# Smaller squares in gated linear attention, 32-row tiles in the delta rule's state steps, four column groups in compression

**Profile.** One profiled execution on the slowest core, in us unless ns is written; L12 is line 12 of the kernel. 1 busy time (PEld: TensorE's weight loads), 2 busy tenths in 40 slices (PEclk: granted clock), 3 DMA queues, 4 the chain that ended last, 5 costly groups with the idle time before them and its releaser, 6 DMA issues.

```text
span 1964.3 us, 35428 instructions
## 1 busy us (share of the span) xinstructions
PE 1890.3 (96%) x14000; PEld 1647.3 (84%) x14000; DVE 1474.6 (75%) x2676; ACT 1120.8 (57%) x2091; POOL 352.2 (18%) x335
## 2 busy tenths in 40 slices
PE   7999999999999999989999999899999998889998
PEld 6888887988888888879888998578888986678887
DVE  7976785788768866877876678777765888777665
ACT  5554566565546555665655464666554564756554
POOL 3521000522112211003321001001221120002212
PEclk9999999999999999999999999899999999999999
DMA  7556543365566655414655643034655451235552
GB/s 266 193 177 197 175 140 116 110 193 192 174 193 194 192 176 183 161 38 135 213 185 178 193 150 116 27 131 155 200 179 177 131 184 37 108 103 182 186 181 84
DMA packets 88725, 309.52 MB, mean 158 GB/s; under 512 B 9840, under 2 KB 11632, under 8 KB 88176
## 3 DMA queue, kind: packets, MB, share of 16 engines
q1 hardware_dynamic: 88272, 305.03, 48.0%
q10 hardware_dynamic: 288, 2.23, 0.3%
HBM read 306.17 MB, written 1.05 MB: 156 GB/s over the span
## 4 chain that ended last, share of the span: by engine, by line
PE 84%; DVE 7%; ACT 5%; issue 1%; POOL 1%; DMA 1%; SPq 0%; ACTq 0%; DVEq 0%; POOLq 0%
PE ps L174 83%; ACT scratch L188 3%; DVE scratch L199 2%; PE ps L179 1%; DVE w_lo L199 1%; POOL rows L199 1%; ACT scratch L225 1%; DMA ring<-in_w 1%; DVE scratch L211 1%; ACT w_hi L188 1%; DVE stats L216 1%; DVE scratch L205 1%; DVE scratch L226 0%; DVE x L199 0%; DVE scratch L235 0%
## 5 line engine op out<-in xcount | busy, mean ns | idle before, releaser
L199 DVE TENSOR_TENSOR w_lo<-ring,w_hi 128x1024 fp32r<-128x1024 f32 (+3 forms) x573 | 696.0, 1223 | 302.9 <-ACT w_hi L188 300.0
L174 PE MATMUL ps<-h,w_hi 128*128 128x512 f32 (+1 forms) x2912 | 894.9, 368 | 18.4 <-DVE w_lo L199 9.3
L188 ACT ACTIVATE w_hi<-ring 128x1024 fp32r<-128x1024 f32 (+3 forms) x573 | 586.4, 1030 | 476.3 <-PE ps L174 465.0
L174 PE MATMUL ps<-h,w_lo 128*128 128x256 f32 x2512 | 705.8, 281 | 0.0
L174 PEld LDWEIGHTS ps<-h,w_hi 128*128 128x128 f32 x2912 | 524.7, 190 | 118.5 <-issue 19.1
L174 PEld LDWEIGHTS ps<-h,w_lo 128*128 128x128 f32 x2512 | 478.0, 190 | 0.0
L174 PE MATMUL ps<-f,w_hi 128*128 128x512 f32 (+1 forms) x1444 | 418.1, 356 | 1.0 <-DVE f L199 1.0
L174 PE MATMUL ps<-f,w_lo 128*128 128x256 f32 x1184 | 331.1, 280 | 0.0
L174 PEld LDWEIGHTS ps<-f,w_hi 128*128 128x128 f32 x1444 | 254.5, 189 | 43.6 <-issue 1.6
L199 POOL TENSOR_TENSOR f<-f_work,f 128x256 fp32r<-128x256 f32 x132 | 176.6, 1338 | 583.5 <-ACT f L188 583.4
L174 PEld LDWEIGHTS ps<-f,w_lo 128*128 128x128 f32 x1184 | 223.7, 189 | 0.1
(11 more groups left out here) (157 smaller groups left out, 1905.9 us busy)
## 6 DMA issues: line engine op xcount, KB each, us to landing
ring<-in_w SPq DMA_DIRECT2D x518, 512.0 KB, 4.2
ring<-in_w SPq DMA_DIRECT2D x48, 384.0 KB, 3.8
ring<-in_w SPq DMA_DIRECT2D x16, 396.0 KB, 3.4
ring<-in_w SPq DMA_DIRECT2D x8, 256.0 KB, 4.2
stage_consts<-in_ctwo ACTq DMA_DIRECT2D x1, 1122.0 KB, 5.0
stage_consts<-in_cthree ACTq DMA_DIRECT2D x1, 1059.0 KB, 4.9
x<-in_x SPq DMA_DIRECT2D x4, 256.0 KB, 5.5
scratch<-in_m SPq DMA_DIRECT2D x1, 1024.0 KB, 9.2
```

The source lines that it names most:

```text
L174: return self.e.matmul(out, lhsT, rhs, start=start, stop=stop, skip_group_check=free)
L188: return self.e.activation(out, x, func, **k)
L199: return self.e.tensor_tensor(out, a, b, op)
```

**Starting point.**

- measured time: 1965.23 us (1960.14 to 1967.24)
- profiled execution: 1966.17 us, span 1964.3 us
- TensorE matmul busy: 1890.3 us (96%), 14000 instructions
- TensorE weight load busy: 1647.3 us (84%)
- VectorE busy: 1474.6 us (75%)
- ScalarE busy: 1120.8 us (57%)
- chain that ended last: PE 84%, DVE 7%, ACT 5%, DMA 1%
- TensorE busy in 1220:1240, 1240:1260, 1260:1280 (b0): 15.94, 15.91, 16.84 us of 20; granted clock 0.91, 0.83, 1.00
- TensorE busy in 1640:1660, 1660:1680, 1680:1700 (b1): 14.89, 15.62, 18.19 us of 20; granted clock 1.00, 0.83, 1.00

**Task.**

```python
# gated linear attention (4 heads of 64), per chunk
b = jnp.cumsum(ai, axis=2)
diff = b[:, :, :, None, :] - b[:, :, None, :, :]
decay = jnp.exp(jnp.where(causal, diff, -jnp.inf))
scores = jnp.einsum('bhtk,bhsk,bhtsk->bhts', qi, ki, decay)
intra = jnp.einsum('bhts,bhsv->bhtv', scores, vi)
...
# delta rule (4 heads of 64), per token
sa = jnp.einsum('bhvk,bhk->bhv', state, a_t)
state = (state * w_t[:, :, None, :] + sa[..., None] * b_t[:, :, None, :]
         + v_t[..., None] * k_t[:, :, None, :])
y = jnp.einsum('bhvk,bhk->bhv', state, r_t)
...
# compression of keys and values: blocks of 32 tokens, 15 blocks, 2 groups
flat = blocks.transpose(0, 1, 3, 2, 4).reshape(B, nc, G, NSA_CMP_BLOCK * hd)
return jax.nn.gelu(flat @ w1) @ w2
```

**Modification.** In gated linear attention the levels of 32 tokens and more stay as they are (two of seven). The other five are computed only in the four 32x32 squares on the diagonal, four small matmuls for each one of before, and merged in a 32-column tile; after the last level that tile is spread into the full one with one more masked merge for each half. In the delta rule the masked copies by chunk go; the state products become matmuls over 32 rows, one for each chunk, and one copy takes the place of the separate ones for Pt and Q. In compression even and odd products go to two column groups each, and VectorE adds the two parts. The order strings are kept, with one letter fewer where two pieces became one.

```diff
--- before.py
+++ after.py
@@ -41,28 +41,28 @@
 WEAVE = {
     "b0": (
-        "rrrrrkkghhtmkrrrrghgghkrhnlthtrtshsrlhhhrhrhlsrhhrrhshhhshsrsrhhsrhhrhsnnrsrnrnsnrnurvsrruusrvsruvnrvurv"
-        "rnrunrrrnrvrmkurvrnuurrvvruvnrvuvunmmmmmmmmmmmmmmmmmmmmmmmmmmmmmmmmmmmmmm",
+        "rrrrrkkghhtmkrrrrghgghkrhnlthtrtshsrlhhhrhrhlsrhhrrhshhhshsrsrhhsrhhrhsnnrsrnrnsnrnurvsrruusrvsruvnrvurvr"
+        "nrunrrnrvrmkurvrnuurrvvruvnrvuvunmmmmmmmmmmmmmmmmmmmmmmmmmmmmmmmmmmmmm",
...
@@ -2345,6 +2345,7 @@
 
 
 HALVES = (64, 32, 16, 8, 4, 2, 1)
+SMALL = 2
 OVER = 9744
 GN = 20240
 
@@ -2426,7 +2427,6 @@
         self.A2 = self.Td = self.M["A8"]
         self.TAV, self.TA, self.AV = (K.area(at + 4096 + o, w) for o, w in ((0, 512), (0, 256), (256, 256)))
         self.G = G.rearrange("p (k t) -> p k t", k=2)
-        self.Bm, self.Vm, self.TUm = (K.area(at + 1024 * i, 1024, c=4, n=256) for i in (0, 1, 3))
 
 
 class Block2:
@@ -2453,13 +2453,13 @@
         self.lw, self.aa, self.kn, self.kp, self.Bt, self.Kt = (two(OVER + 4617 + 512 * i) for i in range(6))
         self.r, self.k, self.v = (self.MX[:, 2 * i:2 * i + 2, :] for i in range(3))
         self.by_block = [DeltaBlock(K, OVER + 4608 * i, K.rows[:, 256 * i:256 * i + 256]) for i in range(2)]
-        self.Pt, self.Q = (K.area(1024 * i, 1024, k=2, c=4, v=128) for i in range(2))
+        self.PQ = K.area(0, 2048, n=2, k=2, c=4, v=128)
+        self.Pt, self.Q = self.PQ[:, 0], self.PQ[:, 1]
         self.St = K.area(OVER + 9216, 1280, k=2, c=5, v=128)
         self.msk = {n: K.const(a, lambda I, a=a: block_mask(*a), 128, area) for n, a in (("Rb", (32, "incl")), ("Rk", (32, "incl")))}
         self.msk.update({n: K.const(("chunk", *a), lambda I, a=a: by_chunks(block_mask(*a)), 32, area) for n, a in
                          (("N8", (8, "up")), ("A8", (8, "low")), ("Ao16", (16, "join")), ("Ao32", (32, "join")), ("Ak", (32, "up")))})
         self.i32 = K.const("i32", lambda I: by_chunks(np.eye(128)), 32, area)
-        self.c32 = K.const("c32", lambda I: (np.arange(128)[:, None] // 32 == np.arange(4)[None, :]), 4, area)
         self.m32 = K.const("m32", lambda I: np.broadcast_to((np.arange(256) % 32 != 0)[None, :], (128, 256)), 256, area)
         self.c20 = K.const("c20", lambda I: np.full((128, 1), 10 * math.log(2.0)), 1, area)
         self.mu = K.const("mu", lambda I: mix_gain(I, l), 9, area)
@@ -2483,7 +2483,11 @@
         self.P = [K.area(G + 7168 + 512 * i, 512, h=4, t=128) for i in range(2)]
         self.Px = K.area(G + 8192, 512, h=4, t=128)
         self.alr = self.PR[:, 8, 1:257]
-        self.halves = {2 * h: K.const(("right", h), lambda I, h=h: block_mask(2 * h, "right"), 128, area) for h in HALVES}
+        self.halves = {2 * h: K.const(("right", h), lambda I, h=h: block_mask(2 * h, "right"), 128, area) for h in HALVES[:SMALL]}
+        self.halves.update({2 * h: K.const(("right", h), lambda I, h=h: by_chunks(block_mask(2 * h, "right")), 32, area)
+                            for h in HALVES[SMALL:]})
+        self.within = K.const("within", lambda I: block_mask(32, "up"), 128, area)
+        self.Ps = [K.R[:, 128 * i:128 * i + 128].rearrange("p (h t) -> p h t", h=4) for i in range(2)]
         self.ba = K.col(("gla_b", l), lambda I: I["gla_b_a_2"][l], 256, area)
         self.gln = [K.col(("gl" + n, l), lambda I, n=n: I["gla_ln_" + n + "_2"][l], 256, area) for n in "wb"]
 
@@ -2530,7 +2534,7 @@
 
     def block_of(self, what, i):
 
-        return self.by_block[i if what == "rG" else i[0] if what in ("rm", "ri", "ru", "rP", "rS", "rY") else 0]
+        return self.by_block[i if what in ("rG", "rP") else i[0] if what in ("rm", "ri", "ru", "rS", "rY") else 0]
 
     def chains(self):
         some = lambda n, m: [(n, i) for i in range(m)]
@@ -2539,7 +2543,7 @@
                             + [("ru", (tb, n)) for n in range(2)])
         r += inner(0)
         for tb in range(2):
-            r += ([("rG", tb)] + [("rP", (tb, j)) for j in range(2)] + [("rS", (tb, c)) for c in range(4)]
+            r += ([("rG", tb), ("rP", tb)] + [("rS", (tb, c)) for c in range(4)]
                   + [("rY", (tb, j)) for j in range(2)])
         return {"r": r + some("rO", 2), "s": inner(1), "k": some("rkk", 3) + some("rbon", 2), "t": [("rtm", i) for i in (3, 0, 1, 2)],
                 "g": some("gp", 3) + [("gl", 0)], "h": some("ga", 3) + [("gt", 0), ("gd", 0), ("gx", 0), ("gx", 1)]
@@ -2861,27 +2865,25 @@
             ins = e.mm(b[64 * p:64 * p + 64, 128 * j:128 * j + 128], V.TA[:, c], M["Rb"][:, h, :], True, True)
         ins.then_inc(*e.up("summed", (s, "rG", i)))
     elif what == "rP":
-        tb, j = i
-        b = K.bank(e, RB, (s, "rP", tb, j))
-        e.wait_ge(*K.at("masked", (s, tb, "B")))
-        for p in range(2):
-            c = head_cols(2 * p + j)
-            ins = e.mm(b[64 * p:64 * p + 64, 0:256], V.TA[:, c], V.Bm[:, :, c], True, True)
-        ins.then_inc(*e.up("summed", (s, "rP", tb, j)))
-        b = K.bank(e, RB, (s, "rQ", tb, j))
-        e.wait_ge(*K.at("masked", (s, tb, "U")))
-        for m in (1, 2):
+        tb = i
+        b = [K.bank(e, RB, (s, "rP", tb, c)) for c in range(4)]
+        e.wait_ge(*K.at("evicted", (s, "ru", tb, 1)))
+        for m in (3, 1, 2):
             e.wait_ge(*K.at("evicted", (s, "rtm", m)))
-        for x, y in ((T.Btm, V.TUm), (T.Ktm, V.Vm)):
-            for p in range(2):
-                c = head_cols(2 * p + j)
-                ins = e.mm(b[64 * p:64 * p + 64, 0:256], x[:, tb, c], y[:, :, c], x is T.Btm, x is T.Ktm, free=True)
-        ins.then_inc(*e.up("summed", (s, "rQ", tb, j)))
+        for j in range(2):
+            for n, (x, y) in enumerate(((V.TA, T.Btm[:, tb, :]), (T.Btm[:, tb, :], V.AV), (T.Ktm[:, tb, :], T.Vtm[:, tb, :]))):
+                for p in range(2):
+                    h = head_cols(2 * p + j)
+                    for c in range(4):
+                        r = chunk_rows(c)
+                        o = (128 if n else 0) + 64 * j
+                        ins = e.mm(b[c][half_rows(p), o:o + 64], x[r, h], y[r, h], n < 2, n != 1, free=True)
+                        if (n, j, p) == (2, 1, 1):
+                            ins.then_inc(*e.up("summed", (s, "rP", tb, c)))
     elif what == "rS":
         tb, c = i
         b = K.bank(e, RB, (s, "rS", tb, c))
-        for j in range(2):
-            e.wait_ge(*K.at("decay", (s, tb, j)))
+        e.wait_ge(*K.at("decay", (s, tb, c)))
         if c:
             e.wait_ge(*K.at("evicted", (s, "rS", tb, c - 1)))
         else:
@@ -2906,13 +2908,6 @@
         ins.then_inc(*e.up("summed", (s, "rY", tb, j)))
     elif what == "rO":
         pe_head_ln(e, K, T, RB, (s, "r"), i, T.YT, T.rsq, [K.at("evicted", (s, "rY", tb, j)) for tb in range(2) for j in range(2)])
-
-
-def by_chunk(e, T, out, x):
-
-    for c in range(4):
-        ins = e.act(out[:, c, :], x, ACT.Copy, scale=T.c32[:, c:c + 1])
-    return ins
 
 
 def act_delta(e, K, T, what, i):
@@ -2976,28 +2971,18 @@
         name = (s, "ru") + i
         e.wait_ge(*K.at("summed", name))
         e.cp(V.TAV, K.psum(name)[:, :]).then_inc(*e.up("evicted", name))
-    elif what == "ru":
-        tb = i[0]
-        e.wait_ge(*K.at("evicted", (s, "rtm", 1)))
-        e.wait_ge(*K.at("summed", (s, "ri", tb, (6, "r7"))))
-        by_chunk(e, T, V.Bm, T.Btm[:, tb, :]).then_inc(*e.up("masked", (s, tb, "B")))
-        e.wait_ge(*K.at("evicted", (s, "rtm", 3)))
-        by_chunk(e, T, V.Vm, T.Vtm[:, tb, :])
-    elif what == "rG":
-        e.wait_ge(*K.at("evicted", (s, "ru", i, 1)))
-        by_chunk(e, T, V.TUm, V.AV).then_inc(*e.up("masked", (s, i, "U")))
     elif what == "rP":
-        tb, j = i
-        for n, dst in (("rP", T.Pt), ("rQ", T.Q)):
-            e.wait_ge(*K.at("summed", (s, n, tb, j)))
-            e.wait_ge(*K.at("zeroed", (s, "r")))
-            if tb:
-                e.wait_ge(*K.at("evicted", (s, "rS", 0, 3)))
-            b3 = K.psum((s, n, tb, j))[:, 0:256].rearrange("p (c v) -> p c v", c=4)
+        tb = i
+        e.wait_ge(*K.at("zeroed", (s, "r")))
+        if tb:
+            e.wait_ge(*K.at("evicted", (s, "rS", 0, 3)))
+        for c in range(4):
+            e.wait_ge(*K.at("summed", (s, "rP", tb, c)))
+            b4 = K.psum((s, "rP", tb, c))[:, 0:256].rearrange("p (n j v) -> p n j v", n=2, j=2)
             for p in range(2):
-                rr = slice(64 * p, 64 * p + 64)
-                ins = e.cp(dst[rr, j, :, rr], b3[rr])
-            ins.then_inc(*e.up("evicted", (s, n, tb, j)))
+                rr = half_rows(p)
+                ins = e.cp(T.PQ[rr, :, :, c, rr], b4[rr])
+            ins.then_inc(*e.up("evicted", (s, "rP", tb, c)))
     elif what == "rY":
         tb, j = i
         e.wait_ge(*K.at("summed", (s, "rY", tb, j)))
@@ -3134,19 +3119,18 @@
         e.tt(V.G, T.R[:, :, 128 * i:128 * i + 128], K.psum(name)[:, 0:256].rearrange("p (k t) -> p k t", k=2),
              ADD).then_inc(*e.up("evicted", name))
     elif what == "rP":
-        tb, j = i
```

(73 more changed lines are left out.)

**Estimate beforehand.** In the last two blocks' mixing parts the chain of waits was taken to run through ScalarE, VectorE and one DMA, not TensorE. Terms 9 + 5 + 3 + 2 + 3 = 22 us, cut to 16: 1949 us, range 1935 to 1960.

**After the run.** Change in run time: +1.2%.

The changed kernel takes 1986.26 us (median of 4 runs, 1984.91 to 1991.25); the kernel before, beside it, 1966.24 us. The ratio is 1.0115, with a 95% interval of 1.0089 to 1.0141. The profiled execution has a span of 1983.0 us at a mean granted clock of 0.975; before it was 1964.3 us at 0.989.

The account below looks back on a forecast made before the run.

Parts of the forecast that it names:

- its price of the small score matmuls: Inner score halves, per block: 80 records of 85 ns become 320 at 12 ns; half exposed, 3 us gained for both blocks.
- its strongest rival: 380 more small matmul records a block cost 25 ns each in issue, low clock lasts longer: about 1968 us; no own chance.
- all slower outcomes: Whole kernel: slower given 0.04, beside 0.80 for faster by over 0.5% and 0.16 for within 0.5%.
- ScalarE, 9 us expected: Mixing part, last two blocks: masked copies by chunk go; 4.30 us in one block and some 5 us in the other.
- VectorE, 5 us expected: Masked merges: ten of fourteen per block shrink, two full-width ones return; net 2.5 us a block, most on the chain.
- Compression, 3 us expected: 64 records of 7.8 us could halve in four column groups; despite a 5.12 us transfer wait, 1.5 us a block.
- this wait: Compression: eight weight units, six ring slots; the last wait 5.12 us for a transfer starting only after the first release.
- TensorE, 5 us for scores and state products: Last two blocks: 3 us from small score matmuls, 2 us from state products, at most 1 us a block.
- a longer stretch of low clock: Part of the strongest rival: emptier TensorE gets the lower clock for longer than the 20 to 30 us seen before.

**Why the prediction was wrong.**

The forecast was 1949 us, a gain of 16 us; the kernel became 20 us slower (1986.26 against 1966.24 us, ratio 1.0115).

**The main cause: the small score matmuls run faster than their instructions arrive.** The change issues the scores of the five inner levels as 320 matmul records of 64x32 columns in a block instead of 80 of 64x128. In the stretch where they stand among the delta rule's 32x32 ones, TensorE runs 256 instructions in 2 us and then stands for 1.0 to 1.9 us, again and again: 13.7 us of such gaps in the two blocks, 1.1 us in the first one before. Each time a 16 KB packet of the instruction queue had started 2.2 to 2.8 us before TensorE went on. This part of the change alone made the kernel 1.12% slower (22 us), with 15.2 us of gaps. With one wide 128x128 product in place of each four squares (its scores are then not the right ones), and all else of that part kept, 3.3 us of gaps were left and it was 0.06% slower, which is nothing (interval 0.9994 to 1.0019). With one product of 128 by 32 columns in place of four squares, at nearly the same granted clock and with 2.8 us of gaps, it was 0.25% slower. So of the 22 us the larger part comes with the extra instructions: some 17 us by these medians (1.0112 over 1.0025), some 10 us by the two mixing stretches of the profiled executions, which leave out what varies elsewhere (each from the SwiGLU layer ahead of a block to the block's last 192 matmuls; together 386.6 us before, 401.7 us with the squares, 392.0 us with the narrow product, 386.1 us with the wide one). The other 5 us come with the narrow product and the longer low clock that goes with it. No run kept the squares and took the gaps away.

The step of the prediction that failed is its price of the small score matmuls, 12 ns each and so a gain of 3 us, taken from a row of busy time. A dense run of them in the changed kernel has 15 ns each, but busy time leaves the gaps out, and with them it is 27 ns. The prediction named a price of 25 ns as its strongest rival, as the cost of each one in issue, and gave all slower outcomes 4 in 100. The size was nearly right, the place was not: the time is lost between blocks of 256 instructions and not on each. The rival's time of about 1968 us was still 18 us too low: 13 ns more for 760 records in both blocks are 10 us, and it had nothing for the row of evictions told below. Nothing in the rows spoke for so small a chance: the kernel before already had two such gaps in this stretch, 1.1 us together. The Trainium skill, "Runtime: NRT & Kernel Launch", section "Instruction fetch mechanics", says that instructions come in blocks of 256, 16 KiB each. The trace agrees, with six more packets of 16 KB for 1536 more instructions and 255 to 257 instructions between successive gaps. The Trainium skill says in the same section that the cost of crossing such a border is mostly hidden. In this dense stretch it was not, at 1.0 to 1.9 us each.

**ScalarE, 9 us expected: the copies went, and the chain took a row of evictions instead.** The masked copies by chunk are gone, and ScalarE is busy for 17 us less. But the change joins two pieces of the order, each for two of the four heads, into one. Before, in the first block's second token block, four evictions of one piece stood on the chain and the other four were hidden between other work; now eight of 378 ns stand in a row, 3.1 us, with VectorE's next piece behind them. In the first token block, where 4.8 us of copies had been on the chain, the chain went through TensorE for 9.6 us instead and was no shorter. The delta rule part alone was 0.46% slower (9 us). With half of its evictions left out it was at 1.0000 (0.9975 to 1.0024), so the row costs what this part loses. That the joining puts it on the chain is read from the chains; no run parted the pieces again. The step that failed is that work removed from the chain was counted in full, and neither the merge of pieces nor the work beside the copies was.

**VectorE, 5 us expected: nothing.** The merges did shrink from 720 to 293 ns. The kernel with only these small merges, its products left wide, took as long as the one before (ratio 1.0006). VectorE was not what set the end of that stretch, or the other chains took the time up; which of the two was not tried. The step that failed is that shorter work on VectorE was counted as shorter chain.

**Compression, 3 us expected: none.** Its matmuls became shorter, 5.3 us instead of 7.8 us in the first block, but the last weights are fetched only once a slot is free. In this part alone TensorE's wait for the ring rose from 1.6 to 4.3 us in the first block and from 1.0 to 4.5 us in the second, and the ratio was 1.0016 (0.9997 to 1.0036). The prediction had named this wait and still took 3 us; the step that failed is that shorter matmuls were counted where the chain waits for the transfer. The two pieces of them on the chain took 3.45 us before and 3.47 us after.

**TensorE, 5 us for scores and state products: none.** For the scores the sign was wrong, as told above. The state products did become quick (96 records in 1.24 us), but with the delta rule part alone TensorE then stood for 3.04 us behind them, 0.69 us before, since it waits for what follows the evictions.

**The clock.** The prediction expected at worst a longer stretch of low clock because TensorE would be emptier. The clock did fall (mean 0.989 to 0.975; in the two mixing stretches the lower level was granted in 75.1 us instead of 17.0 us), but emptiness is not what did it alone. With the kernel before and each inner score product cut into four matmuls of 32 moving columns, TensorE was busy for 20.00 of 20 us at a mean granted clock of 0.58, and for 19.51 of the next 20 us at 0.50, which is 1.2 GHz. The Trainium skill, "TensorE: Matmul & The Clock Gate", section "The HAM clock gate", describes two levels set by how busy the engine has been. The two levels are what the traces show, and in these windows a full or nearly full busy row did not keep the upper one. What made the clock fall, and what the longer low clock costs in the whole change, stays open.

The three parts alone add up to 1.74% and the whole is 1.15% (23.4 and 18.1 us in the mixing stretches), so they overlap. In the whole change, wide products give back 0.46% (10.1 us of the stretches), less than the 1.06% (15.6 us) that they give with the score part alone. How much of each loss hides behind the others was not resolved.

**What to carry to other kernels.**

Before cutting a matmul into small tiles, count instructions per microsecond over the whole run in which they stand, not the busy time of one: here each block of 256 instructions, 128 matmuls with their loads, came 3.3 us or more after the last, though TensorE used one up in 2 us. When two pieces of a woven order are joined, look at what stood between them, since their evictions can form a row that the engines behind it wait for. Here a matmul group that feeds on a ring with fewer slots than it has weights was not made faster by faster matmuls.

**What the runs showed of the hardware that was not expected.**

- TensorE's instructions arrive in packets of 16 KB, one for 256 instructions. In the eleven profiled kernels no two packets of that queue start less than 3.26 us apart. In the changed kernel's dense stretches the starts of successive blocks are 3.3 to 3.8 us apart, 13 to 15 ns for each instruction.
- The lower clock of 1.2 GHz was granted to a TensorE that was busy for 20.00 of 20 us and 19.51 of the next 20 us, when its matmuls had 32 moving columns: the mean clock was 0.58 and 0.50.
- Cutting the moving side alone took next to no time off a matmul of 128 stationary columns. In the kernel with one narrow product and nothing else changed but the score part, successive records started 54 ns apart with 32 moving columns and 57 ns apart with 128, both at the full clock, and 103 ns apart with 32 at the lower one (means, with distances over 0.4 us left out).
- A long run of 2208 matmul records ahead of the changed blocks, at a full granted clock, took 376.9 us in three of the eleven profiled executions and 379.8 us in the other eight: 0.8% that no clock row shows. Each kernel was profiled once, so whether the length goes with the kernel or with the execution stays open.
